# The order of two gathers in each slot of an expert layer

## The diff under test

In the loop over slots GpSimd issues the gather of value rows ahead of the gather of the dot's rows. Waits, buffers and the slots that an iteration serves stay as they are.

```diff
             for s in range(SLOTS_ALL + LAG):
-                if s < SLOTS_ALL:
-                    u_of(s)
                 if LAG - 2 <= s < LAG + 2:
                     v_of(s - LAG + 2)
                 elif s >= LAG + 4:
                     v_of(s - LAG)
+                if s < SLOTS_ALL:
+                    u_of(s)
```

## The computation

```python
def peer_ffn(x, w_query, sub_keys, u_tab, v_tab):
    ...
    def block(xc):
        q = (xc @ w_query).reshape(PEER_TBLOCK, PEER_HEADS, 2, PEER_QDIM // 2)
        s = jnp.einsum('thcd,ckd->thck', q, sub_keys).astype(jnp.float32)
        top_s, top_i = lax.top_k(s, K)
        ...
        best_s, best_j = lax.top_k(cand_s, K)
        experts = jnp.take_along_axis(cand_i, best_j, axis=-1)
        gate = jax.nn.softmax(best_s, axis=-1)
        act = jax.nn.gelu(jnp.einsum('thkd,td->thk', u_tab[experts], xc))
        v = v_tab[experts]
        return jnp.einsum('thk,thkd->td', (gate * act).astype(v.dtype), v)
```

## Where the time went without the edit

| what | value |
|---|---|
| time, median of 3 runs | 2434.84 us (2433.77 to 2440.59) |
| profiled execution: time, span | 2434.32 us, 2432.5 us |
| mean granted TensorE clock | 0.801 of full speed |
| busy: TensorE, VectorE, GpSimd, ScalarE | 72%, 53%, 35%, 15% of the span |
| DMA traffic | 961.30 MB, mean 395 GB/s |
| of it the queue of the gathers | 626.31 MB, 62.6% of the 16 engines' span |
| chain that ended last | DMA 43% (value rows 24%, dot rows 5%), PE 39%, DVE 7% |

### Profiler output for the unedited kernel

The page is one execution under the profiler, slowest core; times in us unless marked ns, Lnnn a source line. Parts: engine busy times, 40 slices in busy tenths (PEclk is TensorE's granted clock), DMA queues, the critical chain, the costliest instruction groups (busy, mean ns, idle before and its releaser), DMA issues.

```text
span 2432.5 us, 30394 instructions
## 1 busy us (share of the span) xinstructions
PE 1752.2 (72%) x9939; PEld 969.5 (40%) x9939; DVE 1301.3 (53%) x2580; ACT 357.2 (15%) x837; POOL 840.4 (35%) x595
## 2 busy tenths in 40 slices
PE   8999999989998887778675666869533343346334
PEld 6777766643786665555412213217200000000000
DVE  0600112262786896566959562344788754555553
ACT  0001101330421111110201020012200001012111
POOL 0000000000033433343424241323456677677673
PEclk9999999999998998988887878979755555555555
DMA  9989999999799999999999999999999999999997
GB/s 386 377 342 360 370 385 368 370 377 373 281 390 406 405 406 410 407 404 407 410 377 400 389 397 402 420 421 421 420 420 421 420 422 421 421 422 422 422 421 316
DMA packets 213311, 961.30 MB, mean 395 GB/s; under 512 B 23841, under 2 KB 89378, under 8 KB 122754
## 3 DMA queue, kind: packets, MB, share of 16 engines
q0 software_dynamic: 84432, 626.31, 62.6%
q1 hardware_dynamic: 92914, 300.39, 31.9%
q10 hardware_dynamic: 35808, 32.65, 4.0%
HBM read 952.77 MB, written 14.88 MB: 398 GB/s over the span
## 4 chain that ended last, share of the span: by engine, by line
DMA 43%; PE 39%; DVE 7%; issue 4%; ACTq 3%; POOL 1%; SPq 1%; ACT 0%; POOLq 0%; DVEq 0%
DMA sb<-in_peer_v,sb 24%; PE bank L1215 14%; DMA sb<-in_nsa_t 10%; PE bank L1695 5%; DMA sb<-in_peer_u,sb 5%; PE bank L1978 4%; PE bank L1581 3%; PE bank L1628 3%; DVE sb L2729 3%; PE bank L1286 2%; PE bank L1314 2%; ACTq L462 2%; DMA sb<-in_nsa_v 2%; DMA sb<-in_w_out 1%; DMA sb<-in_a_v 1%
## 5 line engine op out<-in xcount | busy, mean ns | idle before, releaser
L2729 DVE CUSTOM_DVE_ANT_0 sb<-sb 128x2048 f32<-128x2048 f32 x288 | 659.7, 2293 | 431.1 <-DMA sb<-in_peer_u,sb 426.4
L1978 PE MATMUL bank<-sb 128*32 128x512 f32 x2304 | 465.4, 857 | 495.3 <-DMA sb<-in_peer_v,sb 466.4
L2845 POOL DMA_INDIRECT sb<-in_peer_v,sb x288 | 491.5, 1707 | 541.2 <-PE bank L1978 457.1
L2845 POOL DMA_INDIRECT sb<-in_peer_u,sb x288 | 340.5, 1182 | 469.3 <-DVE sb L2729 274.0
L1978 PEld LDWEIGHTS bank<-sb 128*32 128x32 f32 x2304 | 60.6, 126 | 798.7 <-DMA sb<-in_peer_v,sb 730.1
L1215 PE MATMUL bank<-sb 128*128 128x288 f32 x1408 | 351.4, 409 | 8.1 <-DMA sb<-in_tokens_t 8.1
L1695 PE MATMUL bank<-sb 128*128 128x256 f32 x1024 | 277.5, 430 | 69.3 <-DMA sb<-in_nsa_t 64.2
L1215 PEld LDWEIGHTS bank<-sb 128*128 128x128 f32 x1408 | 265.7, 191 | 92.8 <-issue 13.9
L1695 PEld LDWEIGHTS bank<-sb 128*128 128x128 f32 x1024 | 248.0, 309 | 111.6 <-DMA sb<-in_nsa_t 77.5
L1172 ACT ACTIVATE sb<-sb 128x32 f32<-128x32 f32 x288 | 86.2, 315 | 669.8 <-PE bank L1978 294.6
L2829 POOL DMA_DIRECT2D out_a<-sb x1 | 0.5, 547 | 503.4 <-PE bank L1314 503.4
(11 more groups left out here) (412 smaller groups left out, 1481.5 us busy)
## 6 DMA issues: line engine op xcount, KB each, us to landing
sb<-in_a_k SPq DMA_DIRECT2D x128, 512.0 KB, 7.2
sb<-in_a_v SPq DMA_DIRECT2D x128, 512.0 KB, 6.7
sb<-in_w_in SPq DMA_DIRECT2D x43, 1024.0 KB, 9.1
sb<-in_w_out SPq DMA_DIRECT2D x32, 1024.0 KB, 17.0
sb<-in_w_query SPq DMA_DIRECT2D x32, 1024.0 KB, 9.9
sb<-in_nsa_t SPq DMA_DIRECT2D x200, 128.0 KB, 10.7
sb<-in_nsa_t ACTq DMA_DIRECT2D x184, 128.0 KB, 12.7
sb<-in_nsa_v SPq DMA_DIRECT2D x64, 128.0 KB, 19.2
```

The source lines that it names most:

```text
L1978: mm = pe.matmul(bank[g % 2][32 * c:32 * c + 32, :], diag[j % 4], rows[:, 512 * c:512 * c + 512], start=(s in FIRST), stop=(s in LAST), sk ...
L2729: dve.tensor_tensor_reduce(out=u, in0=u, in1=replica(g), scale=1.0, scalar=0.0, op0=ALU.mult, op1=ALU.add, accum_out=act8[:, r % 2, j:j + ...
L2845: pool.indirect_dma_start(rows[j % 4], None, dram[table], bass.IndirectOffsetOnAxis(ap=idx, axis=0)).then_inc(full[j % 4], 16)
```

## Expected

The prediction took the DMA engines as the bound; with no byte or instruction removed and waits absorbed by buffers, the sum was 2434.8 us plus or minus a few. It forecast 2434 us, 8 times in 10 between 2425 and 2444.

## Measured

About level: a run takes 0.23% more time than it did.

With the change the kernel takes 2440.14 us (median of 20 executions) against 2433.86 us (20 executions): a ratio of 1.0023, 95% interval [1.0015, 1.0030]. That is slower by 0.23%, some 6 us. Two of the 20 executions with the change were disturbed (4243.70 and 5287.70 us); ratio and interval rest on the other 18. The profiled execution took 2448.12 us, with a span of 2446.3 us against 2432.5 us. It is the longest of these 18, 8 us above the median, and shows the loss at more than twice its usual size.

What follows compares the result with a forecast made beforehand.

Steps and rivals of the forecast that it cites:

- The DMA engines do not notice it: At GpSimd's waits: both rings keep four buffers, several MB stay queued behind a wait, so it costs the DMA engines nothing.
- There is almost none: From the first gathers to the end: almost no idle DMA time to fill, so almost nothing to gain.
- the 5 to 10 us that filled gaps might have brought: In the 383 GB/s stretch beside sample attention: value rows ahead of a late dot fill gaps; faster had chance 0.21.
- Waits move from VectorE to TensorE by some tens of us: At GpSimd's gathers: of 340.8 us waiting for TensorE and 193.3 us for VectorE, some tens shift to TensorE.
- Value rows come one slot earlier against the dots: In the gather sequence: value rows of slot s-10, not s-11, stand between dots s and s+1; one slot is 4.98 us.
- At a round's start the rows wait about 1 us for the first diagonal: At each round's start: rows land 4.98 us earlier and wait about 1 us for ScalarE's first diagonal.
- the price of 38 us for the slow side: At 36 round starts: 1.06 us each not absorbed, 38 us, giving about 2473 us; slower had chance 0.21.
- from the slack of a buffer, not from the stream: At a round's start: the rows' wait of about 1 us for the diagonal uses buffer slack and does not slow the stream.
- At the end the dots' delay is hidden: At the end: the last dot's rows land one block of value rows later, hidden by ten more blocks that follow.
- The sum is 2434.8 us plus or minus a few us: For the whole kernel: the total of all steps, 2434.8 us; a time within 0.3% had chance 0.58.

## Looking back

### Why the prediction was wrong

**The main cause.** The kernel became slower by 0.23% because the DMA engines are left without requested work a little longer, in two places where GpSimd waits for TensorE at a value gather and the next dot's gather stands behind it. The times show where. Value rows first only before slot 32 gave 1.0009 [1.0000, 1.0018]; only in slots 32 to 159, beside the attention, 1.0013 [1.0003, 1.0024]; only from slot 160 on, 1.0002 [0.9991, 1.0013]. The first two sum to 1.0022, the whole change measured 1.0023; with intervals this wide so close a sum is partly luck. The traces show what was lost: in the profiled execution, the longest of 18, the DMA engines moved 5.3 MB less between 700 and 1600 us, worth 12.6 of its 13.8 us more. Over the eight kernels profiled, one execution each, the sum of the nine rates between 700 and 1600 us falls from 3623 GB/s to 3570 as the span grows from 2428.2 us to 2446.3 us, with one tie and no pair out of order.

**At the start** the first value gather, which waits until TensorE is done with weights that lie in its buffer, now stands ahead of the dot's rows of slot 9. GpSimd's timeline of the kernel before:

```profile
679.78 0.94 POOL L2845 DMA_INDIRECT sb<-in_peer_u,sb  x1 [4.23 <-issue]
683.84 0.94 POOL L2845 DMA_INDIRECT sb<-in_peer_u,sb  x1 [3.13 <-DVE sb L2729]
695.09 0.94 POOL L2845 DMA_INDIRECT sb<-in_peer_v,sb  x1 [10.31 <-PE bank L1628]
696.33 0.94 POOL L2845 DMA_INDIRECT sb<-in_peer_u,sb  x1 [0.30 <-issue]
```

and after:

```profile
678.31 0.94 POOL L2845 DMA_INDIRECT sb<-in_peer_u,sb  x1 [4.23 <-issue]
693.61 0.94 POOL L2845 DMA_INDIRECT sb<-in_peer_v,sb  x1 [14.36 <-PE bank L1628]
694.85 0.94 POOL L2845 DMA_INDIRECT sb<-in_peer_u,sb  x1 [0.30 <-issue]
```

Before, the dot's rows were asked for at 683.84 us and GpSimd waited 10.31 us afterwards. After, it waits 14.36 us first, and the same rows go out at 694.85 us. In the slice from 690 us the DMA share fell from 0.91 to 0.72, 1.9 us of ten; with the change before slot 32 alone it was 0.71, and in the five profiled kernels that were changed only from slot 32 on it was 0.88 to 0.94. One gather of 1 MB held back is 2.5 us at 421 GB/s, which is the size of this loss.

**Beside the attention** one dip comes with the change and not without it. Between 1030 and 1070 us, in one execution of each kernel, the five profiled kernels with a changed order or a tighter wait in slots 32 to 159 each have a slice of 10 us at 269 to 361 GB/s, at a share of 0.76 to 0.94. The three that have the order of before in these slots stay at 378 GB/s or more, at a share of 0.97 or more. The slice from 1050 us, before and after:

```profile
1050.00:1060.00 10.00, 4.63 (x14) 3.96 (x15) 4.86 (x8) 0.00 (x0) 1.70 (x2) 0.66 1.03 403
```

```profile
1050.00:1060.00 10.00, 5.64 (x25) 3.64 (x18) 7.47 (x14) 0.63 (x3) 6.89 (x4) 0.69 0.94 347
```

The kernels in which GpSimd only waited one or two slots tighter, with nothing gathered earlier, have this dip too (298 and 323 GB/s), so the tighter wait is enough for it.

The deepest dip after is that from 1430 us, 97 GB/s at a share of 0.32. Three of those five kernels have one between 1420 and 1440 us, and none of the other three. GpSimd around it:

```profile
1408.94 0.94 POOL L2845 DMA_INDIRECT sb<-in_peer_v,sb  x1 [1.52 <-PE bank L1978]
1410.18 0.94 POOL L2845 DMA_INDIRECT sb<-in_peer_u,sb  x1 [0.30 <-issue]
1438.37 0.94 POOL L2845 DMA_INDIRECT sb<-in_peer_v,sb  x1 [27.25 <-PE bank L1978]
1439.61 2.19 POOL L2845 DMA_INDIRECT sb<-in_peer_u,sb  x1 [0.30 <-issue]
```

and TensorE, which works on the attention and comes to its value rows only afterwards, before and after:

```profile
1416.04 3.62 PE L1761 MATMUL bank<-sb 128*32 128x512 f32 x8 [1.86 <-DMA sb<-in_nsa_t]
...
1421.92 2.33 PE L1761 MATMUL bank<-sb 128*32 128x512 f32 x5 [2.26 <-DMA sb<-in_nsa_t]
```

```profile
1417.83 5.88 PE L1761 MATMUL bank<-sb 128*32 128x512 f32 x8 [9.73 <-DMA sb<-in_nsa_t]
1430.16 4.48 PE L1761 MATMUL bank<-sb 128*32 128x512 f32 x5 [6.45 <-DMA sb<-in_nsa_t]
```

GpSimd stands 27.25 us at a value gather. By 1413.1 us the dots of 116 slots were done and 118 gathers of dots issued, so two of the four 1 MB buffers for dots were free; asked for, they would have kept the DMA engines busy for 2.1 MB at 421 GB/s, 5.0 us by this estimate. The gather that goes out at 1439.61 us could have gone some 26 us sooner. The order of before would have let only this one go, since the next would again stand behind the same value gather: 1 MB, 2.5 us. The slice lost some 6.8 us (a share of 0.32), so by this estimate the order explains less than half of this dip. The rest goes with TensorE's longer waits for the attention's loads (9.73 and 6.45 us, where the same waits were 1.86 and 2.26 us before), and dips of this kind come without the change too: 252 GB/s from 1350 us in the kernel changed only from slot 160 on, ahead of that slot. The Trainium skill, page "DMA: Bandwidth & Descriptors", section "Anatomy of one DMA — SWDGE (gpsimd) path", says that DMA engines do not wait on semaphores; the issuing sequencer waits before it dispatches. The trace agrees: the gather behind the held one starts 1.24 us after it, not before.

**What stays open** is how the loss beside the attention splits. With GpSimd waiting tighter for TensorE in slots 32 to 159, and nothing gathered earlier, the kernel measured 1.0009 [0.9997, 1.0021] for one slot and 1.0012 [1.0003, 1.0022] for two, so the wait costs something, by the second just clear of noise. The same waits with the value rows asked for one slot earlier gave 1.0013, and with two 1.0027 [1.0017, 1.0038]. The last two middles suggest that asking for value rows sooner adds a part, but the intervals overlap. Two ways would lead there.

The first is that value rows asked for sooner delay the attention's loads, for which TensorE then waits. The Trainium skill, page "DMA: Bandwidth & Descriptors", section "Issuing engines are not separate DMA queues", says that DMAs issued by ScalarE, SyncE or GpSimd run on the same 16 engines and interleave. One trace bears this out: with the wait two slots tighter TensorE's waits for the attention's loads (`nsa_t` and `nsa_v`, 620 to 1600 us) sum to 80.6 us, against 139.3 us before. But with the change they sum to 148.9 us, and two kernels that are unchanged in slots 32 to 159 have 146.3 and 149.6 us. So it is not shown that the change delays loads: the two long waits above are not seen in the sum.

The second, which no experiment separates, is that value rows land before their diagonal and TensorE waits for ScalarE. These waits between 620 and 1740 us, before and after:

```profile
PE bank L1978 <- ACT sb L1172: 19.5, 5, 6.5
```

```profile
PE bank L1978 <- ACT sb L1172: 30.1, 7, 9.2
```

They are 26.9 us with value rows first in slots 32 to 159 alone and 43.7 us with one slot more, but 13.0 and 6.3 us with the tighter wait alone; each is from one execution. A fifth value buffer, which would move the rows without the wait, was not tried.

Point by point:

- "The DMA engines do not notice it", since both rings keep four buffers and several MB stay queued behind a wait: this step failed, and with it the sum, which put the wait at nothing. It holds in the pure stream (1.0002). It fails where TensorE stays away from its value rows for longer than the queued rows last, 27.25 us in the dip above, and at the start, where little is queued yet: there the loss measured 1.0009, beside the attention 1.0013. The prediction knew of waits of up to 25.9 us and did not set them against the few MB, which last 2.5 us each at 421 GB/s.
- "There is almost none" of idle DMA time, so no gain: right on the gain (the 5 to 10 us that filled gaps might have brought did not come), but taken for proof that there could be no loss either. A full DMA share of the kernel before says that work was asked for in time, not that there is slack in the asking.
- Waits move from VectorE to TensorE by some tens of us: right over the whole run (the idle time ahead of value gathers that TensorE ended rose by 54.6 us, that of the dots' gathers that VectorE ended fell by 71.4 us), but not from 1150 us on, where they hardly moved. One trace counts for little here: up to 1150 us two executions of the same instructions differed by 23 us in each of these waits.
- Value rows come one slot earlier against the dots: right, in the stream the dots lie 16.1 us and TensorE's value rows 11.1 us later than before, a difference of 5.0 us.
- At a round's start the rows wait about 1 us for the first diagonal: wrong, and so was the price of 38 us for the slow side. The rows taken for the first slot of the round (2368.55 us before) were the last slot of the round before it; the first came at 2373.52 us, 9.2 us after its diagonal began. After the change the diagonal begins at 2380.42 us and the rows land at 2384.65 us, still 4.2 us to spare. TensorE did wait for a first diagonal once in the pure stream after the change, 4.7 us at 1822 us; the DMA share stayed at 1.01, so that it takes "from the slack of a buffer, not from the stream" was right there.
- At the end the dots' delay is hidden: right. The last dot is 16.1 us later than before, the last value rows 13.6 us and the end of the span 13.8 us.
- The time, 2434 us with a range from 2425 to 2444 us: the measured 2440.14 us lies in the range, and the difference lies within 0.3%. That is the width of the range and not the mechanism: "The sum is 2434.8 us plus or minus a few us" had no sign and no term for the loss, and the few us are real and on the slower side.

### What to carry to other kernels

An engine that issues two streams of transfers in order couples them: whatever the first waits for, the second waits for too. Put first the stream whose wait is short and whose consumer is steady, and set the longest wait of the other (here 27 us for TensorE, against 2.5 us for each MB queued) against what is still queued at that moment, at the start and beside other work above all, not against the mean. Where the DMA engines are already saturated, a new order has little to win and can lose, and how much shows in slices of 10 us, not in a share over the whole run.

### What the runs showed of the hardware

Two programs that issue the same work up to slot 160 had their dips in different places (312 GB/s from 1270 us in the kernel before, 252 GB/s from 1350 us in the run changed only from slot 160 on). Why they differ between executions the runs do not show. Twelve executions of the kernel changed only from slot 160 on lay between 2429.57 and 2439.54 us, so a difference of a tenth of a per cent needs many of them. And an issue that waits less is no gain by itself: with two or more dot buffers empty for some 575 us instead of 70 us the kernel lost only 0.12%, and the execution in which this was counted took 2430.04 us, no longer than the kernel before.
